# First loads of a decoder-layer kernel issued in order of use and gated, with the products of the first tile of x for two weight pairs leading

### What is the reference?

```python
D_MODEL, D_FF = 1024, 2816          # x: (2, 8192, 1024) float32
def rms_norm(x, g):
    x32 = x.astype(jnp.float32)
    inv = lax.rsqrt(jnp.mean(x32 * x32, axis=-1, keepdims=True) + EPS)
    return (x32 * inv * g.astype(jnp.float32)).astype(x.dtype)
def swiglu(h, w_gate, w_up, w_down):
    return (jax.nn.silu(h @ w_gate) * (h @ w_up)) @ w_down
...
    x = x + 0.5 * swiglu(rms_norm(x, ffn1_norm[l]), ffn1_w_gate[l], ffn1_w_up[l], ffn1_w_down[l])
    h = rms_norm(x, mix_norm[l])
    z = h @ w_in[l]
    ...
    x = x + mixed @ w_out[l]
    x = x + 0.5 * swiglu(rms_norm(x, ffn2_norm[l]), ffn2_w_gate[l], ffn2_w_up[l], ffn2_w_down[l])
return rms_norm(x, final_norm)
```

### What does the change do?

The first loads are put into another order, and each group of them waits for another to land. The loads of x's tile 0 come first; the weights of pairs 0 and 1 (four slots) wait for the second of tile 0's four chunks; tile 1 of x waits for the third slot of weights; slots 4 and 5 wait for the third chunk of tile 1; the halo and the small tensors follow on the queue of tile 1. The leading products become pair 0 and then pair 1 on tile 0; the norm of tile 1 is listed after them, then its products. In the scheduler, a transfer may no longer overtake one listed before it on the same queue (`behind`), over the whole kernel. The arithmetic is the same.

```diff
--- before.py
+++ after.py
...
@@ -156,12 +156,14 @@
             pre.add(dma["prev"])
         pre.discard(None)
         o.pre = sorted(pre, key=lambda q: q.n)
+        o.behind = self.issued.get(eng) if dma is not None else None
         g = Gauge()
         g.psum = self.psum
         fn(g)
         o.busy, o.tail, o.table = g.busy, g.tail, g.table
         if dma is not None:
             dma["prev"] = o
+            self.issued[eng] = o
             o.busy = self.ISSUE[eng]
             o.tail = 2600.0
             o.mark = g.bytes
@@ -178,6 +180,8 @@
     RATE = 240.0
 
     def reach(self, a, b):
+        if b.behind is a:
+            return 0.0
         if a.dma is None and a.eng == "pe" and b.eng == "pe" and b.dma is None:
             return 0.0
         return a.tail
@@ -187,14 +191,14 @@
         free = {e: 0.0 for e in self.ENG}
         seq = {e: [] for e in self.ENG}
         ready = [0.0] * len(ops)
-        left = [len(o.pre) for o in ops]
+        left = [len(o.pre) + (o.behind is not None) for o in ops]
         open_ = {e: [] for e in self.ENG}
         fifo = {e: 0 for e in self.ENG}
         table, wire = None, 0.0
         begin = [0.0] * len(ops)
         done = [0.0] * len(ops)
         for o in ops:
-            if not o.pre:
+            if left[o.n] == 0:
                 open_[o.eng].append(o)
         todo = len(ops)
         while todo:
@@ -239,7 +243,7 @@
             seq[e].append(o)
             todo -= 1
             for s in o.succ:
-                r = end + self.reach(o, s)
+                r = end + self.reach(o, s) if s.behind is not o else free[e]
                 if r > ready[s.n]:
                     ready[s.n] = r
                 left[s.n] -= 1
@@ -257,7 +261,7 @@
         for o in sorted(ops, key=lambda q: -begin[q.n]):
             t = span - (done[o.n] - begin[o.n])
             for s in o.succ:
-                t = min(t, late[s.n] - self.reach(o, s) - (done[o.n] - begin[o.n]))
+                t = min(t, late[s.n] - self.reach(o, s) - (o.busy if s.behind is o else done[o.n] - begin[o.n]))
             if o.n in follow:
                 t = min(t, late[follow[o.n].n] - o.busy)
             late[o.n] = t
@@ -269,6 +273,11 @@
         for o in self.ops:
             for q in o.pre:
                 q.succ.append(o)
+            if o.behind is not None:
+                if o.behind in o.pre:
+                    o.behind = None
+                else:
+                    o.behind.succ.append(o)
         first = self.run([float(o.n) for o in self.ops])
         tail = [0.0] * len(self.ops)
         for o in reversed(self.ops):
@@ -944,9 +953,9 @@
             kind, nlead = lead
             if kind == "plain":
                 plain_t(0, *get(0), 0)
+                plain_t(1, *get(1), 0)
+                lead_mid()
                 plain_t(0, *get(0), 1)
-                lead_mid()
-                plain_t(1, *get(1), 0)
                 halo_gu(0, *get(0))
                 fin_pair(0)
                 plain_t(1, *get(1), 1)
@@ -1498,16 +1507,23 @@
         x0, x1 = X
         toks = []
         load(gains[:, 0:NGCOL], gains_d, su["gains"], gains.k(), "act")
-        for t in range(2):
-            for i in range(4):
-                toks.append(load(x0[:, t, 2 * i:2 * i + 2, :].rearrange("p a b -> p (a b)"), x_d[0, t][:, i * 1024:(i + 1) * 1024],
-                                 xsem[4 * t + i], x0.k(t, slice(2 * i, 2 * i + 2)), "act" if t == 0 and i % 2 == 1 else "sp"))
+
+        def load_x0(t, i, extra=()):
+            return load(x0[:, t, 2 * i:2 * i + 2, :].rearrange("p a b -> p (a b)"), x_d[0, t][:, i * 1024:(i + 1) * 1024],
+                        xsem[4 * t + i], x0.k(t, slice(2 * i, 2 * i + 2)), "act" if t == 0 and i % 2 == 1 else "sp", extra)
+        for i in range(4):
+            toks.append(load_x0(0, i))
         S.op("pool", lambda e: e.memset(ones[:], 1.0), writes=[ones.k()])
         S.op("pool", lambda e: e.memset(epst[:], EPS), writes=[epst.k()])
         S.op("act", lambda e: e.activation(out=sm[0][:, 8:9], in_=epst[:, 0:1], func=AF.Ln), reads=[epst.k()], writes=[sm[0].k()])
-        gates[0] = [toks[5]]
+        gates[0] = [toks[1]]
+        st_["released"] = -2
         w_issue()
-        load(xh[:].rearrange("p a b -> p (a b)"), xh_d, su["xh"], xh.k(), "sp", [wsem[1]["prev"]])
+        for i in range(4):
+            toks.append(load_x0(1, i, [wsem[2]["prev"]]))
+        gates[4] = [toks[6]]
+        release(2)
+        load(xh[:].rearrange("p a b -> p (a b)"), xh_d, su["xh"], xh.k(), "sp")
         load(identf[:], ident_d, su["ident"], identf.k(), "sp")
         load(gattn[:], gattn_d, su["gattn"], gattn.k(), "sp")
         load(esink[:, :, 0], sinks_d, su["sinks"], esink.k(), "sp")
@@ -1542,13 +1558,15 @@
             rstd_of(b, width(t), 1.0 / D, r)
             return r
 
-        for t in range(2):
+        def norm_x0(t):
             r = norm_full(x0, t, 6 + t, 2)
             for kc in range(8):
                 h_mul(x0, kc, t, G_FFN1, r)
-        bg.extend(h_sums()[:3])
+        norm_x0(0)
 
         def lead_mid_first():
+            norm_x0(1)
+            bg.extend(h_sums()[:3])
             rh = norm_full(None, "h", 6)
             for kc in range(8):
                 later(("h", "h"), lambda kc=kc: h_mul(None, kc, "h", G_FFN1, rh))
```

More of the change, by code:

```diff
@@ L114 @@
 class Op:
-    __slots__ = ("n", "eng", "fn", "pre", "dma", "busy", "tail", "table", "succ", "late", "at", "left", "ready", "mark", "count", "tagline", "rk", "wk")
+    __slots__ = ("n", "eng", "fn", "pre", "dma", "busy", "tail", "table", "succ", "behind", "mark", "count")
 class Sched:
@@ L127, in __init__ @@
         self.sems = {name: es.enter_context(nc.semaphore("s_" + name)) for name in self.ENG}
-        self.mark = 0
+        self.issued = {}
     def dma_sem(self, name):
```

### What does the profiler show before the change?

The page is one execution under the profiler, slowest core; times in us unless marked ns, Lnnn a source line. Parts: engine busy times, 40 slices in busy tenths (PEclk is TensorE's granted clock), DMA queues, the critical chain, the costliest instruction groups (busy, mean ns, idle before and its releaser), DMA issues.

```text
span 1187.0 us, 18031 instructions; the slowest of 8 cores (1178.9 to 1187.0 us)
## 1 busy us (share of the span) xinstructions
PE 1110.0 (94%) x5884; PEld 513.5 (43%) x5884; DVE 749.0 (63%) x1385; ACT 478.7 (40%) x827; POOL 98.6 (8%) x182
## 2 busy tenths in 40 slices
PE   1499999899989999999999999999999999999994
PEld 0155555454444444444443344444444444444442
DVE  1446665745477785776678576583559687765834
ACT  3134444112355464444325444411255455444112
POOL 1000001002000000011001100110100001101100
PEclk9899999999999999999999999999999999999998
DMA  9325444725922139546539845475762036454554
GB/s 195 82 49 96 72 72 67 152 50 92 168 39 36 22 56 231 101 85 94 88 50 205 163 72 94 69 160 87 123 109 37 18 54 107 73 103 70 83 96 142
DMA packets 36859, 111.63 MB, mean 94 GB/s; under 512 B 3616, under 2 KB 13984, under 8 KB 36000
## 3 DMA queue, kind: packets, MB, share of 16 engines
q0 software_dynamic: 31584, 88.62, 45.5%
q1 hardware_dynamic: 4752, 20.78, 5.6%
q10 hardware_dynamic: 432, 1.07, 0.4%
HBM read 190.67 MB, written 8.39 MB: 168 GB/s over the span
## 4 chain that ended last, share of the span: by engine, by line
PE 83%; DMA 6%; DVE 4%; issue 3%; ACT 2%; SPq 0%; DVEq 0%; ACTq 0%; POOLq 0%; POOL 0%
PE psall L783 41%; PE psall L1050 16%; PE psall L1183 9%; PE psall L1013 4%; PE psall L1451 4%; DMA w_sb<-wf 3%; DMA identf_sb<-ident 3%; PE psall L795 2%; PE psall L748 2%; PE psall L906 2%; DVE x_sb L1558 1%; DMA w_sb<-wm 1%; DVE hq_sb L682 1%; PE psall L1333 1%; PE psall L1222 1%
## 5 line engine op out<-in xcount | busy, mean ns | idle before, releaser
L783 PE MATMUL psall<-hq_sb,w_sb 128*128 128x512 bf16 x1344 | 308.7, 379 | 2.5 <-ACT p_sb L711 1.3
L783 PE MATMUL psall<-ht_sb,w_sb 128*128 128x512 bf16 x1008 | 236.0, 381 | 11.9 <-DVE w_sb L579 9.7
L579 DVE TENSOR_TENSOR w_sb<-w_sb 128x512 bf16<-128x512 bf16 (+1 forms) x480 | 181.9, 414 | 72.8 <-DMA w_sb<-wf 47.5
L783 PEld LDWEIGHTS psall<-hq_sb,w_sb 128*128 128x128 bf16 x1344 | 129.9, 98 | 164.8 <-issue 14.2
L714 DVE TENSOR_TENSOR u_sb<-psall,u_sb 128x512 f32<-128x512 f32 x168 | 113.3, 686 | 96.1 <-ACT u_sb L711 91.5
L562 POOL DMA_DIRECT2D w_sb<-wf x148 | 82.8, 560 | 938.4 <-DVE u_sb L714 371.9
L783 PEld LDWEIGHTS psall<-ht_sb,w_sb 128*128 128x128 bf16 x1008 | 95.5, 98 | 137.7 <-issue 31.6
L741 ACT ACTIVATE sq_sb<-x_sb 128x512 bf16<-128x512 f32 x112 | 68.8, 627 | 205.9 <-DVE x_sb L917 139.7
L711 ACT ACTIVATE u_sb<-psall 128x512 f32<-128x512 f32 x168 | 99.7, 593 | 119.4 <-PE psall L783 103.7
L1183 PE MATMUL psall<-hq_sb,w_sb 128*128 128x512 bf16 x544 | 128.0, 381 | 5.4 <-DMA w_sb<-wm 2.0
L1050 PE MATMUL psall<-a_sb,w_sb 128*128 128x512 bf16 x528 | 125.1, 379 | 3.2 <-DVE x_sb L917 3.2
(11 more groups left out here) (94 smaller groups left out, 856.8 us busy)
## 6 DMA issues: line engine op xcount, KB each, us to landing
w_sb<-wf POOLq DMA_DIRECT2D x128, 512.0 KB, 7.7
w_sb<-wm POOLq DMA_DIRECT2D x16, 768.0 KB, 15.5
outT<-x_sb SPq DMA_DIRECT2D x16, 512.0 KB, 7.0
w_sb<-wf POOLq DMA_DIRECT2D x20, 384.0 KB, 8.8
x_sb<-xs SPq DMA_DIRECT2D x2, 2048.0 KB, 21.0
x_sb<-xs SPq DMA_DIRECT2D x6, 512.0 KB, 20.3
eb_sb<-biasT SPq DMA_DIRECT2D x2, 1024.0 KB, 6.6
mk_sb<-maskT SPq DMA_DIRECT2D x2, 1024.0 KB, 12.5
```

The source lines that it names most:

```text
L579: S.op("dve", lambda e: e.tensor_tensor(out=w[:, o, 0:c], in0=w[:, i0, 0:c], in1=w[:, i1, 0:c], op=op), reads=[w.k(i0, slice(0, c)), w.k(i ...
L783: inst = e.matmul(ps[b], lhsT=w[:, wi, c * 128:(c + 1) * 128], rhs=h_op(which, c)[0], start=(start and c == 0), stop=(c == 3), skip_group_ ...
```

### How fast was the old version?

| what | value |
|---|---|
| time, median of 3 (lowest to highest) | 1190.84 us (1188.94 to 1191.68) |
| profiled execution: its time, its span | 1188.67 us, 1187.0 us |
| spans of the 8 cores | 1178.9 to 1187.0 us |
| TensorE (PE) busy | 1110.0 us, 94% |
| VectorE (DVE), ScalarE (ACT) busy | 749.0 us, 63%; 478.7 us, 40% |
| DMA moved | 111.63 MB, mean 94 GB/s |

### Faster or slower?

New time over old: 0.9824, so faster.

The changed kernel took 1169.28 us (median; 1168.29 to 1171.38), the kernel before 1190.72 us in the same comparison: a ratio of 0.9824, 95% interval 0.9811 to 0.9838, 21.4 us faster. The forecast was 1172 us, within 1165 to 1182. The cores' spans are 1160.9 to 1166.7 us.

The account below looks back on a forecast made before the run. The first transfers were taken to bound the kernel's start. Dense work from about 43 us with 64 products done, against 62.6 us before, saves 20 us, less 1 to 2 for a slow restart: 1172 us, range 1165 to 1182.

Parts of the forecast that it names:

- Products on tile 0 begin near 18 us, 64 of them end by 32 to 45 us, dense work begins near 43 us: Kernel start: tile 0 and two slots take about 16 us; 64 products need no tile 1, which lands near 31 us.
- The sum: Kernel start: 2.1 MB of tile 0 plus 1 MB of slots first; tile 1 behind 5.7 to 6.3 MB at 199 GB/s.
- A gain of 20 us less 1 to 2: Kernel start: 64 products done at about 43 us instead of 62.6 us, minus 1 to 2 us; the gain should last.
- The restart: After the change, TensorE restarts slowly at the start of dense work, giving back 1 to 2 us of the gain.
- the late slot 0: Kernel before: first weight slot issued only at 19.9 us, behind five others, so the first 16 products start at 37.55 us.
- The rule as the strongest danger: Whole schedule: keeping listed order reshuffles it and a blocked queue delays weights in every stage, 1195 us; slower given 0.06.
- the order of use and the 64 products: Kernel start: tile 0 and two slots load first; 64 products needing no tile 1 take 14 to 27 us.

### Why was the prediction right?

The main cause of the 21.4 us is that five weight slots no longer overtake x and slot 0, the first weight slot, in the first 40 us; slot 0 and tile 1 of x land earlier, and the scheduler plans accordingly. Before, five of the six first weight slots went out at 1.6 us beside x, because only slot 0 had a gate and the scheduler let the others pass it. Tile 1 of x then reached its last squares at 35.45 us and slot 0 landed at 39.4 us. One added loop that put all six slots behind the old gate, with nothing else edited, gave 1169.33 us against 1192.04 (ratio 0.9807, 0.9774 to 0.9840); the scheduler's rule that no transfer overtakes one listed before it on its queue, alone, gave 1166.39 against 1191.31 (0.9797). The first is as fast as the full change (1169.28, 0.9824), the second a little faster. The full change without that rule, so that slots overtake again, keeps only about half of the gain (1179.01 us).

The Trainium skill, page "DMA: Bandwidth & Descriptors", section "Queues, rings and completion order", says that each DMA engine takes turns between the queues that have work for it, packet by packet. The runs agree in so far as x on its queues and weights on another delayed each other: with five of the six slots issued at 1.6 us, beside x, under an otherwise new plan, tile 1's last squares began at 35.50 us; with the slots behind x (the rule alone), the last square of all began at 24.5 us. That the turns change with each packet, no run here shows.

Point by point:

- *Products on tile 0 begin near 18 us, 64 of them end by 32 to 45 us, dense work begins near 43 us.* Measured 19.20, 36 and 44.03 us. The sum was right for these reasons: two slots and tile 0 come first, and tile 1 comes behind the slots.
- *A gain of 20 us less 1 to 2.* The first down product of the half-step came 19.2 us earlier, and the stretch behind it hardly changed (979.2 us before, 978.1 after). The restart is there: the granted clock was 0.70 of full speed in the stretch in which TensorE started again, and 36 products took 10.26 us, 2.5 us more than at the 0.216 each of full stretches. The prediction charged this to the new kernel alone, but the kernel before had such a restart too, at 52.24 us: eight products took 3.57 us, 1.8 us more. In the difference it gives back some 0.7 us, less than the 1 to 2 forecast. The Trainium skill, "TensorE: Matmul & The Clock Gate", section "What's actually happening", says that the low level is the default and activity releases it. The trace of before agrees in one place, with a granted clock of 0.62 over the idle stretch from 43.5 to 52.2 us, and not in another: for the first 37 us the clock is given as 1.00, though TensorE was busy for only 6.87 of them.
- *What held the first products before.* The prediction named the late slot 0, and for the first 16 products that was wrong. Slot 0 landed at 39.4 us, after they had begun; they stood behind tile 1's column sums (36.74 us) in TensorE's fixed order. And the 8.8 us wait behind them was a fault of the scheduler's plan, eight products of pair 2 placed ahead of 44 that needed no such sums. But slot 0 was the next thing in the way. With the new plan but the old order of the slots the kernel took 1182.51 us, and its products started at 41.67 us, right after slot 0 had landed at 41.4; with the rule alone they started at 26.14. So of the rule's gain the plan is some 9 us, and the traffic, in which the late slot 0 held the products, the other 15.
- *The rule as the strongest danger.* This was the wrong way round. The prediction credited the order of use and the 64 products and took the rule for a risk (1195 us). The rule alone takes 24.9 us off; with the rule and the new products but the old list of loads it is 1165.57 us. Against that, the gated list of the full change costs some 4 us: tile 1 waits for the third slot, and between 37 and 43.5 us TensorE has 1.64 us of work. Putting the 64 products on tile 0 first is worth some 9 us only because of these gates (1179.15 us without it); with all of x first it is worth less than the measurement resolves.

So the time came out as forecast, since the forecast was made from when the bytes arrive; the credit went to the wrong part of the change. Why the scheduler, without the rule, put pair 2's products first was not tried.

### What carries over to other kernels?

A gate on the first of several transfers does not hold back the ones behind it if they may pass, and here the gated one then landed last: look at the time of issue of every first load, and hold back the whole group or keep the queue in order. When an operation seems to wait for a transfer, compare the landing with its start; in a fixed order of instructions it may stand behind another's wait. Before a start is rebuilt, try the smallest part alone: here one loop gave what three changes gave together.

### What was not expected of the hardware?

Neighbouring cores do not get their first bytes at the same rate, and it shows in their spans. Windows of cores 0 and 1 (start and end; length; busy us of PE, PEld, DVE, ACT and POOL; granted clock; DMA share; GB/s), with the no-overtaking rule alone (all of x first) and then in the full change:

```profile
0.00:24.00 24.00, 5.95 (x12) 0.82 (x12) 2.42 (x4) 10.25 (x19) 3.83 (x12) 1.00 0.75 194
...
0.00:24.00 24.00, 7.57 (x16) 1.21 (x17) 4.09 (x7) 11.29 (x20) 3.81 (x12) 1.00 0.85 218
```

```profile
0.00:24.00 24.00, 9.15 (x22) 2.44 (x23) 5.39 (x8) 7.12 (x12) 2.75 (x10) 1.00 0.80 169
...
0.00:24.00 24.00, 8.84 (x20) 2.19 (x21) 5.39 (x8) 7.13 (x12) 2.75 (x10) 0.88 0.77 154
```

With the rule alone all four even cores moved 191 to 194 GB/s in this stretch, all four odd ones 218 to 223, and the spans are 1161.1 to 1167.2 us on the even and 1153.4 to 1156.5 us on the odd cores. In the full change the split is there too, but by pairs: of cores 0 and 1, 2 and 3, 4 and 5, 6 and 7, one moved 165 to 175 GB/s and the other 147 to 154, and the spans are 1160.9 to 1163.2 us on the faster ones (0, 3, 4 and 6) and 1166.2 to 1166.7 on the others. In the kernel before the rates are 199 to 209 GB/s, and the difference is small. Which core of a pair has the longer span changes from run to run. The time is that of the slowest core, so what a kernel gains on its faster cores does not show in it. The cause of the split was not tried.
